# Reordering the queues of three engines around a causal convolution and around a linear-attention stage

## The chip, the core and the metric

One core of one Trainium2 chip runs the whole program. The metric is the device time of one execution in microseconds. TensorE (PE) multiplies 128x128 tiles into PSUM, VectorE (DVE), ScalarE (ACT) and GpSimd (POOL) do the element work, and SyncE (SP) issues most DMAs. Each engine runs its own instructions in the order written; between engines there are only semaphores (`S("name")`): `then_inc` counts up when an instruction is done, `wait_ge` holds the engine's whole queue until the count is reached.

## The reference, cut to what matters

The model is three layers on 256 tokens of width 1024: a gated linear attention plus stick-breaking attention layer, a conformer convolution layer, and a layer with latent attention (MLA), a bidirectional gated scan (HGRN2) and a Fourier mixer; each has a SwiGLU network behind it. The change touches the convolution and the third layer's mixer.

```python
def conformer_conv(h, w_pw1, b_pw1, w_dw, b_dw, ln_g, ln_b, w_pw2, b_pw2):
    a = h @ w_pw1 + b_pw1
    u = a[..., :D_MODEL] * jax.nn.sigmoid(a[..., D_MODEL:])
    u = lax.conv_general_dilated(u, w_dw[:, None, :].astype(u.dtype), window_strides=(1,),
                                 padding=[(CONV_WIDTH - 1, 0)], ...) + b_dw      # 31 taps, by channel
    uf = u.astype(jnp.float32)
    mu = jnp.mean(uf, axis=-1, keepdims=True)
    var = jnp.mean(jnp.square(uf - mu), axis=-1, keepdims=True)
    u = ((uf - mu) * lax.rsqrt(var + EPS) * ln_g + ln_b).astype(h.dtype)
    return jax.nn.silu(u) @ w_pw2 + b_pw2

# latent attention, 4 heads, queries in 2 blocks of 128, 512 keys (256 latent + 256 context)
    s = jnp.einsum('bqhd,bkhd->bhqk', qi, k).astype(jnp.float32) * scale
    pr = jax.nn.softmax(s, axis=-1).astype(v.dtype)
    o = jnp.einsum('bhqk,bkhd->bqhd', pr, v)

# gated scan, forward and backward, chunks of 64
    decay = jnp.exp(jnp.where(causal, bcum[:, :, None] - bcum[:, None], -jnp.inf))
    scores = jnp.einsum('bthk,btshk,bshk->bhts', qc, decay, kc)
    o = jnp.einsum('bhts,bshv->bthv', scores, vc) + jnp.einsum('bthk,bhkv->bthv', qc * jnp.exp(bcum), state)
```

The convolution's layer also needs, for the third layer, the mean square of each context token (`ctx`), and the modulation rows `c @ w_mod`; both are worked in beside it.

## The kernel before, in words

**Weights.** All large weights come as 1 MB units through two raw buffers. A unit is split in two parts so that three matmuls give nearly float32 precision: ACT writes the high part (`hi`, L252), DVE the rest (`lo`, L256), and PE waits for `lo_done`. There are 3 slots: `hi(u)` waits until unit u-3 has been multiplied. SP loads raw unit u once `lo(u-2)` is done. In `feature_unit` one unit is 48 matmuls on PE, three for each of its 16 blocks (L269 to L271).

**Convolution stage.** For each of the 8 channel blocks k, PE multiplies unit k of `w_pw1` (value and gate half) into a PSUM bank. DVE scales it by the norm's factor into PWR (`scaled`, L1877), ACT takes the sigmoid into SIG (L1444), and DVE multiplies both into CU (`gate`, L1884, `cu_done`). SP then copies CU with shifts into U4 with four DMAs (`packed`, L802), and goes on to the next raw unit only behind these. PE runs `conv(k)`: 64 small matmuls (L1009) on U4 and the taps W4, which DVE lays out (`taps_laid`, L1865). PE's order is unit 0, unit 1, unit 2, conv 0, unit 3, conv 1, ..., unit 7, conv 5, conv 6, five sums, conv 7, three sums (L1030). ACT reads each result into HN (`conv_read`, L1437). PWR, SIG and the unit's PSUM bank have two buffers each, U4 has four. `mod_rows` (L691) is one DVE product-and-sum for a modulation row; GpSimd loads the next row's data when it is done.

Then the layer norm: the mean MU (L1456), HN minus MU in four pieces of two blocks (DVE, L1906), their squares in four pieces (ACT, L1459), the sums of squares on PE (L1035), the factor RS (L1463, L1465), scaling, SiLU, and the split for the next product. Between the first sums and the sums of squares PE does `ctx_sums` (L374), ACT `ctx_factor` behind the squares.

**Third layer, attention and scan.** Eight attention rounds i (head i//2, query block i%2). PE: scores(i+2), transposes of the weights PR(i), values of round i-1, and beside them the scan's work: `hg_transpose`, and from round 3 on `hg_level(0, i-3)`. DVE takes the maximum of a round's scores (`ml_max`, L2062), ACT the exponential with its sum (L1620), DVE the reciprocal and the scaling of PR (L2090, L2092). Between these DVE works on the scan: `hg_exclusive` (L2010), `hg_key_exponents(1)` (L1979), `hg_query_exponents` (L2016), `pair_queries` (L2074), `hg_key_sum` and `pair_copy` (L2083). ACT has, in its order of one round, the copy of the transposed weights (L1632), the exponential of round i+2, and `hg_pair_decay`; GpSimd makes the pair exponents when `pair_queries` two levels before is done.

After the rounds come the levels of the second direction. `hg_states(d)` (L2116 to L2126) runs the state recurrence on DVE after PE's `hg_update(d)` (L1195, L1204), `hg_gated_queries(d)` (L2027) makes QF; PE then adds state times QF to the output (L1260, L1265), and after the last masked copies `pair_copy(1, 5)` the products with HI (L1274).

The reused names: `U_PW1`, `U_OUT2` are the numbers of the first units of the convolution's first product and of the third layer's output product.

## Time and profile before

| | us |
|---|---|
| median of 3 runs | 1083.79 (1082.94 to 1084.63) |
| the profiled execution, as timed | 1084.63 |
| its span in the profile | 1082.8 |
| PE busy | 1025.7 (95%) |
| DVE busy | 657.5 (61%) |
| ACT busy | 507.1 (47%) |
| POOL busy | 70.4 (7%) |
| mean DMA rate | 173 GB/s |
| mean granted clock of PE | 0.984 |

Starts of instructions are counted from the start of the span. A busy PE is one that has a matmul in it; a gap of PE in front of an instruction is shown with the engine that ended it. The convolution stage lies from about 336 to 435 us, attention and scan from about 777 to 850 us.

### The profile page before, as it was taken

Reading aid. Unit: us, or ns where it says so; the run is one execution under the profiler, and the core shown is the slowest. Engines: PE = TensorE matmul, PEld = TensorE weight load, DVE = VectorE, ACT = ScalarE, POOL = GpSimd, SP = SyncE. Lnnn points to the kernel's source line nnn. Section 1 sums busy time; section 2 is a strip of 40 time slices with the busy share of each in tenths; the row PEclk is TensorE's granted clock in tenths of the full one; section 3 lists DMA queues with packets and bytes.
Section 4 is the critical chain, followed back from the end, with each engine's and each line's share of the span. In section 5 each row is a group of like instructions: output and inputs, shape, how many; then the busy total and the mean of one; then the engine's idle time right before and its main releaser. Section 6 shows DMA issues by size and latency. Waiting matters only on the chain.

```text
span 1082.8 us, 16431 instructions
## 1 busy us (share of the span) xinstructions
PE 1025.7 (95%) x7060; PEld 889.8 (82%) x7060; DVE 657.5 (61%) x727; ACT 507.1 (47%) x577; POOL 70.4 (7%) x84
## 2 busy tenths in 40 slices
PE   7998989999999997999999998999998879999996
PEld 5996878898988885988888886898557868889886
DVE  5556567676667664677777554352579664554444
ACT  6466455344445425553543443554465444334432
POOL 0000200000000000000000000000237000000000
PEclk9999999999999999999999998999999999999999
DMA  7541447666764773458788554222000435455541
GB/s 266 195 162 73 156 171 264 231 230 230 232 222 149 265 238 120 156 194 285 282 288 287 179 195 171 96 85 110 1 1 2 143 130 193 169 182 194 179 170 40
DMA packets 34046, 187.68 MB, mean 173 GB/s; under 512 B 3777, under 2 KB 8129, under 8 KB 15297
## 3 DMA queue, kind: packets, MB, share of 16 engines
q1 hardware_dynamic: 25920, 155.66, 41.0%
q0 software_dynamic: 7200, 27.27, 7.3%
q10 hardware_dynamic: 864, 3.88, 0.9%
q8 instruction: 46, 0.75, 0.3%
q14 instruction: 16, 0.12, 0.0%
HBM read 181.09 MB, written 1.05 MB: 168 GB/s over the span
## 4 chain that ended last, share of the span: by engine, by line
PE 87%; DVE 5%; ACT 4%; DMA 2%; issue 1%; POOL 0%; SPq 0%; DVEq 0%; ACTq 0%
PE PS L269 13%; PE PS L270 12%; PE PS L271 12%; PE PS L548 11%; PE PS L550 11%; PE PS L549 11%; PE PS L1009 2%; PE PS L561 1%; DMA raw<-wstream 1%; PE PS L298 1%; PE PS L299 1%; PE PS L300 1%; DVE w_lo L256 1%; ACT w_hi L252 1%; PE PS L1224 1%
## 5 line engine op out<-in xcount | busy, mean ns | idle before, releaser
L256 DVE TENSOR_TENSOR w_lo<-raw,w_hi 128x2048 fp32r<-128x2048 f32 x140 | 320.6, 2292 | 211.6 <-ACT w_hi L252 211.6
L252 ACT ACTIVATE w_hi<-raw 128x2048 fp32r<-128x2048 f32 x141 | 269.0, 1910 | 174.0 <-PE PS L271 102.1
L548 PE MATMUL PS<-w_hi,a_hi 128*128 128x512 f32 x528 | 210.6, 399 | 5.7 <-DVE a_lo L477 4.2
L549 PE MATMUL PS<-w_lo,a_hi 128*128 128x512 f32 x528 | 206.8, 392 | 0.0
L550 PE MATMUL PS<-w_hi,a_lo 128*128 128x512 f32 x528 | 206.8, 392 | 0.0
L269 PE MATMUL PS<-a_hi,w_hi 128*128 128x256 f32 (+1 forms) x608 | 187.0, 308 | 15.0 <-DVE a_lo L1915 5.4
L270 PE MATMUL PS<-a_lo,w_hi 128*128 128x256 f32 (+1 forms) x608 | 182.9, 301 | 0.0
L271 PE MATMUL PS<-a_hi,w_lo 128*128 128x256 f32 (+1 forms) x608 | 182.7, 300 | 0.0
L269 PE MATMUL PS<-h_hi,w_hi 128*128 128x256 f32 x528 | 149.8, 284 | 0.4 <-DVE h_lo L711 0.4
L271 PE MATMUL PS<-h_hi,w_lo 128*128 128x256 f32 x528 | 149.7, 284 | 0.0
L270 PE MATMUL PS<-h_lo,w_hi 128*128 128x256 f32 x528 | 149.7, 284 | 0.0
L269 PEld LDWEIGHTS PS<-a_hi,w_hi 128*128 128x128 f32 x608 | 118.2, 194 | 25.0 <-issue 16.3
L270 PEld LDWEIGHTS PS<-a_lo,w_hi 128*128 128x128 f32 x608 | 118.3, 195 | 4.3 <-issue 1.0
L271 PEld LDWEIGHTS PS<-a_hi,w_lo 128*128 128x128 f32 x608 | 118.3, 195 | 3.2
L548 PEld LDWEIGHTS PS<-w_hi,a_hi 128*128 128x128 f32 x528 | 99.8, 189 | 25.7 <-issue 4.6
L550 PEld LDWEIGHTS PS<-w_hi,a_lo 128*128 128x128 f32 x528 | 99.5, 188 | 21.5
L549 PEld LDWEIGHTS PS<-w_lo,a_hi 128*128 128x128 f32 x528 | 99.9, 189 | 18.7
L269 PEld LDWEIGHTS PS<-h_hi,w_hi 128*128 128x128 f32 x528 | 101.4, 192 | 1.7 <-issue 0.5
L270 PEld LDWEIGHTS PS<-h_lo,w_hi 128*128 128x128 f32 x528 | 101.4, 192 | 1.2
L271 PEld LDWEIGHTS PS<-h_hi,w_lo 128*128 128x128 f32 x528 | 101.4, 192 | 0.0
L691 DVE CUSTOM_DVE_ANT_0 MODJ<-modraw,CROW 128x1024 f32<-128x1024 f32 x64 | 77.9, 1217 | 0.4
L640 ACT ACTIVATE h_hi<-PS 128x512 fp32r<-128x512 f32 x33 | 19.7, 596 | 99.1 <-PE PS L561 99.0
(303 smaller groups left out, 1066.1 us busy)
## 6 DMA issues: line engine op xcount, KB each, us to landing
raw<-wstream SPq DMA_DIRECT2D x142, 1024.0 KB, 4.8
modraw<-wmod POOLq DMA_DIRECT2D x48, 512.0 KB, 4.8
U<-CU SPq DMA_DIRECT2D x32, 142.0 KB, 4.1
cst<-cst ACTq DMA_DIRECT2D x1, 1632.0 KB, 9.2
mlw<-mlw ACTq DMA_DIRECT2D x1, 1280.0 KB, 5.4
X<-xT SPq DMA_DIRECT2D x2, 512.0 KB, 5.2
CROW<-crow POOLq DMA_DIRECT2D x1, 1024.0 KB, 5.4
CTX<-ctxT POOLq DMA_DIRECT2D x1, 1024.0 KB, 8.7
```

The lines of the kernel that those rows point to most:

```text
L252: nc.scalar.activation(w_hi[:, slot, :], raw[:, rslot, :], ACT.Copy).then_inc(S("hi_done"), 1)
L256: dve.tensor_tensor(w_lo[:, slot, :], raw[:, rslot, :], w_hi[:, slot, :].bitcast(F32), ALU.subtract).then_inc(S("lo_done"), 1)
L269: nc.tensor.matmul(out, H, xh, start=start, stop=False, **kw)
L270: nc.tensor.matmul(out, H, xl, start=False, stop=False, **kw)
L271: return nc.tensor.matmul(out, L, xh, start=False, stop=stop, **kw)
L298: nc.tensor.matmul(out, xh, wh, start=k == 0, stop=False)
L548: nc.tensor.matmul(out, a_hi[:, k, src, ts], wh, start=k == 0, stop=False, skip_group_check=True)
L549: nc.tensor.matmul(out, a_hi[:, k, src, ts], wl, start=False, stop=False, skip_group_check=True)
L550: i = nc.tensor.matmul(out, a_lo[:, k, src, ts], wh, start=False, stop=k == KT - 1, skip_group_check=True)
L640: nc.scalar.activation(h_hi[:, par_].rearrange("p f t -> p (f t)"), PS[:, bank, :], ACT.Copy)\
L691: dve.tensor_tensor_reduce(out=MODJ, in0=modraw[:, n % 2, :], in1=CROW[:, c, :], scale=1.0, scalar=0.0, op0=ALU.mult, op1=ALU.add, accum_o ...
L1009: i = nc.tensor.matmul(PS[32 * g:32 * g + 32, k % 4, 0:T], W4[:, k % 2, g, q, :], U4[k % 4][:, g, 4 * q:4 * q + T], start=q == 0, stop=q == 7)
```

## The change

Nothing is added to or taken from the arithmetic; two groups of operations change their widths. Four engines' orders are rewritten in two places.

In the convolution stage: ACT's `hi(U_PW1 + 2)` goes from in front of the norm's factor to behind the table load, ahead of the first sigmoid, and each later `hi` from behind its sigmoid to ahead of it. DVE lays out the first two taps ahead of the loop; in the loop `lo` comes first, then `scaled(k + 1)` and `gate(k)`, so a gate waits for the next unit's product; `mod_rows` comes behind the gate. PE does `ctx_sums` ahead of `conv(6)`. The layer norm's subtraction and squares go in two pieces of four blocks, and `ctx_factor` ahead of the squares.

In the third layer: `ml_max(i)` comes at the head of DVE's round i, behind the scan's work of round i-1, where before it stood ahead of it. The multiplication of the output gate by its gain (`hgg`) and `lo(U_OUT2)` move to places ahead of `pair_copy(1, 4)`; `hg_gated_queries(1)` moves behind `hg_states(1)`; PE does `hg_level(1, 4)` ahead of the states' products.

```diff
--- before.py
+++ after.py
@@ -401,7 +401,7 @@
                                              a_hi[:, k, 1, :].bitcast(F32), ALU.add, ALU.subtract)
             i.then_inc(S("act_lo"), 1)
 
-        def folded_act(act, n, before=None, after=None, units=None, last=None):
+        def folded_act(act, n, before=None, after=None, units=None):
             g = prm(FOLDED[n], 0, KT)
             if before:
                 table(before)
@@ -414,8 +414,6 @@
                 i.then_inc(S("norm_hi"), 1)
                 nc.scalar.activation(SQ[:, 2 * j:2 * j + 2, :], X[:, 2 * j:2 * j + 2, :], ACT.Square)\
                     .then_inc(S("norm_sq"), 1)
-            if last is not None:
-                hi(act, last)
             norm_factor(act, n, after)
 
         def folded_lo(dve, n, j):
@@ -1022,6 +1020,7 @@
                     norm_pe(pe, 2)
                 if j >= 2:
                     conv(j - 2)
+            ctx_sums(pe)
             conv(6)
             for k in range(KT):
                 if k == 5:
@@ -1029,9 +1028,8 @@
                 pe.wait_ge(S("cv_read"), k + 1)
                 i = nc.tensor.matmul(PS[:, 6, 0:T], ones, HN[:, k, :], start=k == 0, stop=k == KT - 1)
             i.then_inc(S("ln_sum"), 1)
-            ctx_sums(pe)
             for k in range(KT):
-                pe.wait_ge(S("ln_sq"), k // 2 + 1)
+                pe.wait_ge(S("ln_sq"), k // 4 + 1)
                 i = nc.tensor.matmul(PS[:, 6, T:2 * T], ones, SQ[:, k, :], start=k == 0, stop=k == KT - 1)
             i.then_inc(S("ln_ss"), 1)
             out_units_pe(pe, U_PW2, "cv", 2, 1)
@@ -1248,8 +1246,8 @@
             hg_level(1, 0)
             hg_level(1, 1)
             hg_update(1)
-            hg_level(1, 2)
-            hg_level(1, 3)
+            for l in range(2, 5):
+                hg_level(1, l)
 
             def hg_out(n, h):
                 return PS[half(h % 2), 2 + n % 2, (h // 2) * T + n * 64:(h // 2) * T + n * 64 + 64]
@@ -1265,7 +1263,6 @@
                             nc.tensor.matmul(hg_out(n, h), SX[:, d, n, h * 64:h * 64 + 64],
                                              QF[:, d, h * T + n * 64:h * T + n * 64 + 64],
                                              start=False, stop=False, skip_group_check=True)
-            hg_level(1, 4)
             hg_level(1, 5)
             pe.wait_ge(S("hg_copied"), 13)
             for a in range(2):
@@ -1429,7 +1426,7 @@
             act.wait_ge(S("crow_loaded"), 16)
             nc.scalar.activation(CROW, CROW, ACT.Silu).then_inc(S("crow_done"), 1)
             ffn_act(act, 0, True)
-            folded_act(act, 2, before=LN_EXP, after=SIGMOID, last=U_PW1 + 2)
+            folded_act(act, 2, before=LN_EXP, after=SIGMOID)
 
             def conv_read(k):
 
@@ -1438,15 +1435,14 @@
                     .then_inc(S("cv_read"), 1)
 
             for j in range(N_PW1):
+                hi(act, U_PW1 + j + 2)
+                if j == 1:
+                    ctx_squares(act)
                 act.wait_ge(S("pw_done"), j + 1)
                 if j >= 2:
                     act.wait_ge(S("cu_done"), j - 1)
                 nc.scalar.activation(SIG[:, j % 2, :], PWR[:, j % 2, T:2 * T], ACT.Sigmoid,
                                      bias=prm("bpw1", 8 + j)).then_inc(S("sig_done"), 1)
-                if j:
-                    hi(act, U_PW1 + j + 2)
-                if j == 1:
-                    ctx_squares(act)
                 if j >= 3:
                     conv_read(j - 3)
             for k in range(5, KT):
@@ -1454,11 +1450,11 @@
             table(LN_EXP)
             act.wait_ge(S("ln_sum"), 1)
             nc.scalar.activation(MU, PS[:, 6, 0:T], ACT.Copy, scale=1.0 / D).then_inc(S("ln_a"), 1)
-            for j in range(4):
+            ctx_factor(act)
+            for j in range(2):
                 act.wait_ge(S("ln_d"), j + 1)
-                nc.scalar.activation(SQ[:, 2 * j:2 * j + 2, :], HN[:, 2 * j:2 * j + 2, :], ACT.Square)\
+                nc.scalar.activation(SQ[:, 4 * j:4 * j + 4, :], HN[:, 4 * j:4 * j + 4, :], ACT.Square)\
                     .then_inc(S("ln_sq"), 1)
-            ctx_factor(act)
             act.wait_ge(S("ln_ss"), 1)
             nc.scalar.activation(RS, PS[:, 6, T:2 * T], ACT.Ln, scale=1.0 / D, bias=prm_eps).then_inc(S("ln_a"), 1)
             act.wait_ge(S("ln_a"), 2)
@@ -1880,30 +1876,28 @@
 
             def gate(k):
 
+                if k + 1 < KT:
+                    scaled(k + 1)
                 dve.wait_ge(S("sig_done"), k + 1)
                 dve.scalar_tensor_tensor(CU[:, k, TAPS - 1:TAPS - 1 + T], PWR[:, k % 2, 0:T], prm("bpw1", k),
                                          SIG[:, k % 2, :], ALU.add, ALU.mult).then_inc(S("cu_done"), 1)
 
-            lo(dve, U_PW1 + 2)
+
+            taps_laid(0)
+            taps_laid(1)
+            scaled(0)
             for k in range(KT):
-                scaled(k)
-                if k < 2:
-                    taps_laid(k)
-                else:
-                    mod_rows(dve, 30 + k)
+                lo(dve, U_PW1 + k + 2)
                 gate(k)
-                if k:
-                    lo(dve, U_PW1 + k + 2)
+                mod_rows(dve, 32 + k)
                 if k >= 2:
                     taps_laid(k)
-            mod_rows(dve, 38)
-            mod_rows(dve, 39)
 
             dve.wait_ge(S("cv_read"), KT)
             dve.wait_ge(S("ln_a"), 1)
-            for j in range(4):
-                ks = slice(2 * j, 2 * j + 2)
-                dve.tensor_tensor(HN[:, ks, :], HN[:, ks, :], MU.unsqueeze(1).to_broadcast([P, 2, T]), ALU.subtract)\
+            for j in range(2):
+                ks = slice(4 * j, 4 * j + 4)
+                dve.tensor_tensor(HN[:, ks, :], HN[:, ks, :], MU.unsqueeze(1).to_broadcast([P, 4, T]), ALU.subtract)\
                     .then_inc(S("ln_d"), 1)
             dve.wait_ge(S("ln_a"), 3)
             for k in range(KT):
@@ -2052,10 +2046,6 @@
             dve.tensor_tensor(KPE[:, 0:T], KPE[:, 0:T], KPE[:, T:2 * T], ALU.add).then_inc(S("rope"), 1)
             dve.wait_ge(S("rope"), 5)
             dve.tensor_copy(KPE[:, T:2 * T], CKV[:, 1, T:2 * T]).then_inc(S("rope_done"), 1)
-            dve.wait_ge(S("hg_z"), 1)
-            for a in range(2):
-                i = dve.tensor_scalar(XO[:, 6 + a, :], XO[:, 6 + a, :], prm("hgg", a), None, ALU.mult)
-            i.then_inc(S("hg_g"), 1)
 
             def ml_max(i):
                 dve.wait_ge(S("ml_s"), i + 1)
@@ -2084,15 +2074,13 @@
                                     PS[:, 6 + g % 2, :].rearrange("p (m t) -> p m t", m=8))\
                     .then_inc(S("hg_copied"), 1)
 
-            ml_max(0)
             for i in range(8):
+                ml_max(i)
                 dve.wait_ge(S("ml_exp"), i + 1)
                 dve.reciprocal(MXS[:, 16 + i:17 + i], MXS[:, 8 + i:9 + i]).then_inc(S("ml_rc"), 1)
                 dve.wait_ge(S("ml_rc"), i + 1)
                 dve.tensor_scalar(PR[:, i % 2, :], PR[:, i % 2, :], MXS[:, 16 + i:17 + i], None, ALU.mult)\
                     .then_inc(S("ml_p"), 1)
-                if i < 7:
-                    ml_max(i + 1)
 
                 if i == 0:
                     hg_exclusive()
@@ -2133,19 +2121,23 @@
             pair_copy(0, 6)
             pair_queries(1, 1)
             hg_states(0)
-            hg_gated_queries(1)
             pair_copy(1, 0)
             pair_queries(1, 2)
             pair_copy(1, 1)
             pair_queries(1, 3)
             hg_states(1)
+            hg_gated_queries(1)
             pair_copy(1, 2)
             pair_queries(1, 4)
             pair_copy(1, 3)
             pair_queries(1, 5)
+            lo(dve, U_OUT2)
+            dve.wait_ge(S("hg_z"), 1)
+            for a in range(2):
+                i = dve.tensor_scalar(XO[:, 6 + a, :], XO[:, 6 + a, :], prm("hgg", a), None, ALU.mult)
+            i.then_inc(S("hg_g"), 1)
             pair_copy(1, 4)
             pair_copy(1, 5)
-            lo(dve, U_OUT2)
             mix_split_lo(dve, 1, (0, 1))
 
             dve.wait_ge(S("hg_r"), 1)
```

## Rows read from the trace of the kernel before

**Rows 1.** The page: its line of busy times, the whole span.

```profile
PE 1025.7 (95%) x7060; PEld 889.8 (82%) x7060; DVE 657.5 (61%) x727; ACT 507.1 (47%) x577; POOL 70.4 (7%) x84
```

**Rows 2.** Timeline, convolution's start: start us, length us, engine, line, tiles, [idle before].

```profile
339.80 1.91 ACT L252 ACTIVATE w_hi<-raw 128x2048 fp32r<-128x2048 f32 x1
...
346.92 0.51 ACT L1444 ACTIVATE SIG<-PWR,par 128x256 f32<-128x256 f32 x1
...
342.93 2.29 DVE L256 TENSOR_TENSOR w_lo<-raw,w_hi 128x2048 fp32r<-128x2048 f32 x1
...
347.46 0.49 DVE L1884 SCALAR_TENSOR_TENSOR CU<-PWR,par,SIG 128x256 f32<-128x256 f32 x1
350.43 0.69 DVE L1877 TENSOR_TENSOR PWR<-PS,RS 128x512 f32<-128x512 f32 x1 [2.48 <-PE PS L271]
```

**Rows 3.** Chain of work that ended last, convolution stage: start us, us, what.

```profile
356.14 3.59 PE PS L1009 x64
...
365.68 3.59 PE PS L1009 x64
...
408.02 6.01 DMA U<-CU
414.07 3.66 PE PS L1009 x64
...
419.22 3.45 PE PS L374 x16
422.68 3.47 PE PS L1035 x16
```

**Rows 4.** Timeline of DVE, end of the convolution stage.

```profile
403.88 0.69 DVE L1877 TENSOR_TENSOR PWR<-PS,RS 128x512 f32<-128x512 f32 x1 [3.04 <-PE PS L271]
...
409.16 1.22 DVE L1865 TENSOR_TENSOR W<-cst,par 128x1024 f32<-128x1024 f32 x1
...
420.07 2.50 DVE L1906 TENSOR_TENSOR HN<-HN,MU 128x512 f32<-128x512 f32 x4 [7.17 <-ACT MU L1456]
```

**Rows 5.** Tile U, 367 to 376 us: its four copies, from issue to landing.

```profile
DMA to landing us min/median/max: 4.0/4.2/4.5
```

**Rows 6.** Timeline, attention rounds 0 and 1: DVE, ACT and PE.

```profile
783.86 2.59 DVE L2010 TENSOR_TENSOR GG<-CC,GG 128x2048 f32<-128x2048 f32 x1
...
784.21 0.69 ACT L1620 ACTIVATE PR<-PS,MXS 128x512 f32<-128x512 f32 x1
...
785.52 1.11 PE L1181 MATMUL PS<-cst,KW 128*128 128x128 f32 x4 [1.48 <-ACT KWT L1523]
```

**Rows 7.** Stretches of 1 us: busy time by engine, PE's granted clock (1.00 = 2.4 GHz).

```profile
787.00:788.00 1.00, 1.00 (x2) 0.00 (x0) 0.04 (x1) 0.39 (x1) 0.00 (x0) 0.50 0.00 0
```

**Rows 8.** Timeline, attention rounds 5 to 7 and behind: DVE and PE.

```profile
805.92 0.66 PE L1156 MATMUL PS<-cst,PR 128*128 128x128 f32 x4
...
809.42 0.69 DVE L2062 TENSOR_REDUCE MXS<-PS 128x1 f32<-128x512 f32 x1 [1.78 <-PE PS L1146]
810.03 0.68 DVE L2074 TENSOR_TENSOR KW<-QQ,EX 128x512 f32<-128x512 f32 x1
...
811.45 0.66 DVE L2092 TENSOR_SCALAR PR<-PR,MXS 128x512 f32<-128x512 f32 x1
812.35 1.69 DVE L2074 TENSOR_TENSOR QM<-QQ,EX 128x512 f32<-128x512 f32 x1 [0.23 <-ACT EX L1538]
...
810.40 0.66 PE L1156 MATMUL PS<-cst,PR 128*128 128x128 f32 x4
...
817.88 1.15 PE L1224 MATMUL PS<-KW 128*64 128x64 f32 x32 [1.19 <-DVE KW L2074]
```

**Rows 9.** Timeline, second direction of the scan: DVE and PE.

```profile
828.16 1.60 DVE L2027 TENSOR_TENSOR QF<-QF,QQ 128x1024 f32<-128x1024 f32 x1
...
830.29 2.00 PE L1204 MATMUL PS<-HI,KWT 64*128 64x64 f32 x24
...
836.43 0.80 PE L1260 MATMUL PS<-zero 128*128 128x512 bf16 x2 [2.09 <-DVE SX L2126]
```

## The prediction

> **What bounds the kernel now.** I read the page first: PE is busy for 1025.7 of the span's 1082.8 us [rows 1]. So a reordering can win at most what is left in PE's gaps, and it loses whatever it adds to a gap. Then the chain of waits of the two places that are changed, to see what ends each gap, and last the timelines of DVE, ACT and PE side by side.
>
> In the convolution PE sets the pace: `conv` starts at 356.14 and again at 365.68, a period of 9.54 us, made of one unit (5.8) and one conv (3.6) [rows 3]. DVE sits idle for 3.04 us of each period, waiting for the unit [rows 4]. The end of the stage is another matter. Unit 7 is done at 403.88 [rows 4]; its scaling, a modulation row and the gate follow, SP issues four copies, the last lands 6.01 us after its issue at 408.02, and only then can the last conv start, at 414.07 [rows 3]: 10.2 us behind unit 7. Then come `ctx_sums` (3.45) and the sums of squares (3.47) with nothing between them [rows 3].
>
> In the attention rounds PE is continuous too: from 805.92 to 810.40 is one round, 4.48 us, and the maximum of a round (809.42) waited 1.78 us for its scores [rows 8]. DVE is early there because the maximum is taken ahead of the scan's work, so ACT's exponential runs under that work. Behind the rounds DVE sets the time: PE waits 1.19 us for a pair product at 817.88 [rows 8] and 2.09 us for the last state at 836.43 [rows 9].
>
> **The change part by part.** *Start of the convolution.* `hi(U_PW1 + 2)` runs at 339.80 (1.91 us) under the wait for the norm's sums; the first sigmoid starts at 346.92, right behind the table load, and `lo` of that unit runs at 342.93 (2.29) [rows 2]. Put behind the table load, `hi` runs 346.92 to 348.83 and `lo` to 351.1. Unit 1 is done at about 350.4 [rows 2] and PE's instructions for unit 2 would begin at about 350.1, so PE waits 1.0 us. Behind `lo` come `scaled(1)` (0.6) and `gate(0)` (0.45): CU 0 is ready at 352.15 instead of 347.95 (347.46 + 0.49, [rows 2]). From there to the landing of all four copies takes 1.9 us for the issues (408.02 is the fourth; the first leaves when gate 7 is done at 403.88 + 0.6 + 1.15 + 0.5 = 406.1, for scaling, modulation row, which is as wide as the taps' 1.22, and gate, [rows 2 to 4]) and 4.0 to 6.0 us for the last one [rows 3, 5], so 5.9 to 7.9 us: 358.1 to 360.1. If the queue is as empty as it was for none of these rows, 5 us is the floor, 357.15. Unit 2 ends at 357.0. I take 358.1, as only one other load runs then: conv 0 is 2.0 us later than 356.14; bounds 1.1 and 4.0.
>
> *Inside the loop.* gate(j) now ends 1.1 us behind unit j+1; conv j comes 9.5 us behind that unit. 5.9 to 7.9 us for the copies leave 0.5 to 2.5 us, where there were about 9 us of slack. I cost it at nothing; the cover that does it is one conv and one unit. If the copies take 1 us more than the longest row, each round pays it. The raw loads are queued behind the copies on SP and start 1.1 + 2.6 us behind unit j+1, with 13 us to their first use, so they stay hidden. The moved `hi` and `lo` are also hidden here, in DVE's 3.04 us.
>
> *End of the loop.* This is the largest term. Behind unit 7 DVE has: scaled(7) 0.6, gate(6) 0.45, modulation row 1.2, taps(6) 1.15, `lo` 2.2 (the lengths of [rows 2, 4], less the 0.08 by which neighbours overlap), then gate(7) 0.45: CU 7 is ready 6.1 us behind unit 7, where it was 2.25 (403.88 to 406.1). CU 6, which was long ready, now comes at +1.1. PE: conv 5 to +3.6, `ctx_sums` to +7.1 (they fill the wait), conv 6 when U 6 has landed, +7.0 to +9.0, its end +10.7 to +12.6, five sums of 0.43, conv 7 at the later of +12.9 to +14.8 and U 7's landing, +12.0 to +14.0. Before it was +10.2. The cost is 2.7 to 4.6; I take 3.5, between the ends, since both ends hang on how long the copies take.
>
> *The norm.* `ctx_sums` no longer stand between the two sums, so the squares set the time. Before, PE began the sums of squares at 422.68. The subtraction in four pieces of 0.6 starts at 420.07 [rows 4]; in two pieces of 1.15 the first is ready at 421.2, its squares (about 1 us, an estimate from the 0.69 and 0.49 of half that and a quarter of that width in [rows 2]) at 422.3, and `ctx_factor` fits in between. PE starts at 422.35, waits for nothing after: 0.3 us gained. Bounds: 0 (the squares come later) and 1.3 (as if in small pieces).
>
> Sum of the convolution stage: 2.0 + 3.5 - 0.3 = +5.2; bounds 1.1 + 2.7 - 1.3 = 2.5 and 4.0 + 4.6 = 8.6.
>
> *The maximum behind the scan's work.* Round 0: `hg_exclusive` begins at 783.86 and takes 2.5 us, and ml_max(1), which had ended there, comes behind it [rows 6]. The exponential of round 1 (784.21) moves by 2.5, with it the copy KWT queued behind it on ACT, which releases PE at 785.52 [rows 6]: PE is 2.5 us late. Rounds 1 and 2 have scan work of 2.2 and 1.15 us in front of the maximum too, but there DVE would wait for the scores anyhow.
>
> From round 3 the loop DVE, ACT, DVE is serial: maximum 0.65, exponential with its scale, accumulator and hand-overs 1.1, reciprocal and scaling 0.75, pair_queries 0.6 to 1.0 and pair_copy 0.7 (widths from [rows 8]) make 3.8 to 4.2 us against PE's 4.48. But round 3 has the 1.15 us `hg_key_sum` in it, and on ACT the copy of the transposed weights now stands behind an exponential that is late, as does `hg_chunk_decay(1)`. Carried through round by round, the scaling of round 7 (811.45 before) comes at 815.8, +4.3. Behind it the pair product no longer waits 0.23 us and meets less of GpSimd, and PE's 817.88 becomes about 821.8: +3.9. Bounds: 2.5 if the rounds hide all growth, 5.5 if each of four rounds adds 0.3 more than PE can hide.
>
> *Second direction.* Taking `hg_gated_queries(1)` (828.16, 1.60) away from the front frees DVE, but the next states need `hg_update(1)`, whose last matmuls start at 830.29 and take 2.0 [rows 9]. So the states end 1.2 us earlier. Behind them now stand gated queries (1.2 without GpSimd), a pair_copy and pair_queries (1.2), then PE's level (1,4), 0.95. PE's states' product, which began at 836.43, begins at 836.43 - 1.2 + 1.2 + 1.2 + 0.95 = 838.55. One level less follows it, so the end is +1.1 later. Bounds 0.5 and 2. `lo(U_OUT2)` and the gain fill DVE's wait behind that product: nothing, for `lo` stood behind the last copies and was not waited for.
>
> Sum of the third layer: 3.9 + 1.1 = +5.0; bounds 3.0 and 7.5. Together +10.2, bounds 5.5 and 16.1. Against the profiled execution, 1084.63 us, that is 1094.8. The median of the runs lies 0.84 below that execution, so I forecast 1094.0 us.
>
> **PE's clock.** In the wait at round 0 the clock had fallen: 0.50, the 1.2 GHz level, at 787 to 788, behind a stretch in which PE was busy only in part [rows 7]. A wait that is 2.5 us longer stands at the same place; I take the same loss as before, 1 to 2 us, and no more. The Trainium skill (TensorE: Matmul & The Clock Gate, Part 1) says that a TensorE which waits for data is put back to half rate and its next work starts slow; the trace agrees with it in that stretch. By that rule the longer waits would buy further slow work: that is the third rival below.
>
> **The rivals.**
> *Only the convolution costs.* If PE's round of 4.48 us absorbs the late maxima and the first 2.5 us vanish because the slow stretch falls into the longer wait, the third layer costs 0 to 1: about +5.2, 1089.0. For it: 0.3 to 0.7 us of slack in each round. Against it: that PE waits for KWT in round 0, directly.
> *The copies miss the convs.* Each of the loop's six rounds lacks 0.8 us: +5 more, 1099. For it: a margin of 0.5 us at the longest row. Against it: copies like those of [rows 5] land 3.6 us early.
> *More half-rate work.* Two more stretches like [rows 7], 1.7 us each: +3.4, 1097.4.
> *Faster.* `ctx_sums` (3.45) leave the path between the two sums. If the gates' copies still met their convs and the squares followed at once, that would be worth 3.45, 1080.3. It decides only where conv 7 starts less than 3.45 us later and the squares take no more room than the sums before them; 422.35 against 419.2 says that they do.
> *No difference.* Every late gate and maximum is covered: 1083.8. Against it: the 3.85 us at the end of the loop have nothing left to lie under but `ctx_sums`.
>
> **How the numbers follow.** Forecast 0.50, only the convolution 0.17, missed copies 0.12, more half-rate work 0.12, no difference 0.05, faster 0.04. Time 1094.0; the range goes from just under the second case to just over the fourth, 1088.3 to 1099.5. A difference under 0.2% (2.2 us) is about what cannot be told from none. Slower 0.91, same 0.05, faster 0.04.
>
> **What would show it.** Conv stage: PE waiting about 1 us for w_lo ahead of unit 2; no wait for U in the loop; U released late at conv 6 or 7; conv 7 13 to 15 us behind unit 7; sums of squares directly behind MU. Third layer: the second exponential at +2.5 relative to the first; the scaling of round 7 4 us later relative to round 0; PE waiting for QF or the pair product ahead of the level (1,4). The prediction is wrong if the span between unit 7 and the mean is unchanged, or if PE's gap in front of the L1181 transposes stays at 1.5 us.

## The result and the profile after

The changed kernel takes 1102.1 us (median of four timed runs, 1100.32 to 1104.7) against 1083.47 for the kernel before (four runs): ratio 1.0162, 95% interval 1.0125 to 1.0199. It is slower by 18.6 us, where 10.2 were forecast, and outside the range. The execution that was profiled took 1097.48 us, one of the quick ones of six (1096.35 to 1104.7), so this section reads two profiled executions of the changed kernel: this one, and a second of 1103.4 us (the last experiment), which stands close to the median.

Busy times from the pages of the two executions, whose spans are 1095.7 and 1101.6 us:

```profile
PE 1027.5 (94%) x7056; PEld 889.7 (81%) x7060; DVE 656.5 (60%) x725; ACT 506.8 (46%) x575; POOL 68.6 (6%) x84
...
PE 1030.1 (94%) x7060; PEld 890.9 (81%) x7060; DVE 656.4 (60%) x725; ACT 506.7 (46%) x575; POOL 68.6 (6%) x84
```

The work is that of [rows 1]. PE is busy for 1.8 us more in the first execution and 4.4 in the second, DVE for 1 us less. What grew most is PE's waiting: span less busy time is 57.1 us before, 68.2 and 71.5 after. PE's waits in the first execution by what they wait for (us in all, times, longest), the five of them that the change made or lengthened:

```profile
PE PS L1179 <- ACT KWT L1519: 4.8, 2, 4.6
PE PS L1007 <- DMA U<-CU: 4.3, 3, 2.5
PE PS L1222 <- DVE QM L2064: 3.4, 1, 3.4
PE PS L1033 <- ACT SQ L1456: 3.2, 1, 3.2
PE PS L269 <- DVE w_lo L256: 0.8, 1, 0.8
```

KWT are the scan's transposed keys, which ACT copies behind an exponential; QM are the queries of a pair product. Before, the wait for KWT was 1.5 at the longest [rows 6], the one for U was 0.8 in all, and those for QM at that place, for SQ and for w_lo at unit 2 did not exist. The wait for the last state in [rows 9], 2.1, is gone, and that for the pair product in [rows 8] is 0.7 instead of 1.2.

To compare places, I count the convolution stage from the start of the norm's factor RS (L334) and the third layer from the first maximum. In the kernel before these two, the sums of squares and the states' product are (timeline):

```profile
344.68 0.48 ACT L334 ACTIVATE RS<-PS,epsc 128x256 f32<-128x256 f32 x1 [2.97 <-PE PS L454]
...
422.51 3.62 PE L1035 MATMUL PS<-SQ,cst 128*128 128x256 f32 x16
...
779.53 0.69 DVE L2062 TENSOR_REDUCE MXS<-PS 128x1 f32<-128x512 f32 x1 [0.97 <-PE PS L1146]
...
837.16 3.41 PE L1265 MATMUL PS<-QF,SX 128*64 128x64 f32 x64
```

The changed kernel's convolution stage (timeline; start, length, engine, line, tiles, idle before):

```profile
342.55 0.48 ACT L334 ACTIVATE RS<-PS,epsc 128x256 f32<-128x256 f32 x1 [4.78 <-PE PS L452]
...
349.08 0.39 PE L269 MATMUL PS<-a_hi,w_hi 128*128 128x256 f32 x1 [0.83 <-DVE w_lo L256]
349.55 0.47 DVE L1882 SCALAR_TENSOR_TENSOR CU<-PWR,par,SIG 128x256 f32<-128x256 f32 x1
357.59 3.66 PE L1007 MATMUL PS<-U,W 128*32 128x256 f32 x64 [2.49 <-DMA U<-CU]
...
405.40 0.69 DVE L1873 TENSOR_TENSOR PWR<-PS,RS 128x512 f32<-128x512 f32 x1 [3.09 <-PE PS L271]
411.82 0.48 DVE L1882 SCALAR_TENSOR_TENSOR CU<-PWR,par,SIG 128x256 f32<-128x256 f32 x1
413.49 3.66 PE L1007 MATMUL PS<-U,W 128*32 128x256 f32 x64 [0.88 <-DMA U<-CU]
420.46 3.66 PE L1007 MATMUL PS<-U,W 128*32 128x256 f32 x64 [0.96 <-DMA U<-CU]
426.46 2.36 DVE L1900 TENSOR_TENSOR HN<-HN,MU 128x1024 f32<-128x1024 f32 x2 [11.88 <-ACT MU L1452]
428.83 6.60 PE L1033 MATMUL PS<-SQ,cst 128*128 128x256 f32 x16 [3.22 <-ACT SQ L1456]
```

CU 0 is ready at +7.47 (349.55 + 0.47 - 342.55), and conv 0 starts 7.57 behind it, at +15.04 where it was +11.39. Unit 7 is done at +62.85 (before +59.20): the loop itself adds nothing. Conv 7 starts 15.06 behind unit 7 (before 10.19 [rows 3, 4]). And the sums of squares, 3.62 before, take 6.60: PE stood for 3.22 us in front of them, and what follows runs at the lower of its two clocks, 1.2 GHz (busy time in this stretch by engine, PE's granted clock):

```profile
430.00:432.00 2.00, 2.00 (x7) 1.53 (x6) 0.00 (x0) 0.00 (x0) 0.00 (x0) 0.50 0.00 0
```

How conv 7 comes to be so late is in the chain that ended last (start, us, what):

```profile
399.50 8.14 DMA raw<-wstream
...
407.67 1.92 ACT w_hi L252
...
409.61 0.43 DVE w_lo L256
...
411.82 0.49 DVE CU L1882
...
414.23 6.19 DMA U<-CU
```

The raw load, issued behind the copies of a late gate, is what `hi` waits for, `lo` for `hi`, gate 7 for `lo`, the copies for the gate. CU 7 is ready 6.90 us behind unit 7.

The third layer of the same kernel (timeline):

```profile
787.36 0.69 DVE L2052 TENSOR_REDUCE MXS<-PS 128x1 f32<-128x512 f32 x1 [2.27 <-PE PS L1144]
...
794.84 0.69 ACT L1616 ACTIVATE PR<-PS,MXS 128x512 f32<-128x512 f32 x1
796.16 1.11 PE L1179 MATMUL PS<-cst,KW 128*128 128x128 f32 x4 [4.59 <-ACT KWT L1519]
...
824.01 0.49 DVE L2082 TENSOR_SCALAR PR<-PR,MXS 128x512 f32<-128x512 f32 x1
829.50 1.15 PE L1222 MATMUL PS<-KW 128*64 128x64 f32 x32 [0.73 <-DVE KW L2064]
849.32 1.15 PE L1222 MATMUL PS<-QM,KM 128*64 128x64 f32 x32 [3.40 <-DVE QM L2064]
850.94 2.08 PE L1263 MATMUL PS<-QF,SX 128*64 128x64 f32 x64
```

From the first maximum, the second exponential is 2.80 later than before (784.21 in [rows 6]), PE's transposes 2.81, the scaling of round 7 4.73 (811.45 in [rows 8]), the pair product 3.79 (817.88 there), the states' product 5.95. The last took 3.41 us before and 2.08 here, so that the products with HI are only 3.7 later.

The same places in the second execution of the changed kernel (timeline), and two stretches of it (busy time by engine, then PE's granted clock):

```profile
344.95 0.48 ACT L334 ACTIVATE RS<-PS,epsc 128x256 f32<-128x256 f32 x1 [4.78 <-PE PS L452]
...
360.24 5.35 PE L1007 MATMUL PS<-U,W 128*32 128x256 f32 x64 [2.74 <-DMA U<-CU]
...
425.62 3.66 PE L1007 MATMUL PS<-U,W 128*32 128x256 f32 x64 [1.75 <-DMA U<-CU]
433.99 3.72 PE L1033 MATMUL PS<-SQ,cst 128*128 128x256 f32 x16 [3.21 <-ACT SQ L1456]
...
791.03 0.69 DVE L2052 TENSOR_REDUCE MXS<-PS 128x1 f32<-128x512 f32 x1 [2.27 <-PE PS L1144]
...
857.32 2.81 PE L1263 MATMUL PS<-QF,SX 128*64 128x64 f32 x64
```

```profile
362.00:363.00 1.00, 1.00 (x16) 0.51 (x12) 0.00 (x0) 0.27 (x1) 0.00 (x0) 0.50 0.86 131
...
804.00:806.00 2.00, 2.00 (x8) 1.41 (x8) 0.69 (x1) 0.55 (x2) 0.00 (x0) 0.50 0.00 0
```

Here the sums of squares ran at full clock although PE had stood as long in front of them. Instead the first conv (5.35 for 3.66) and a long part of the first rounds ran at 1.2 GHz. All stretches at 1.2 GHz together, and how long PE was busy in them, for the kernel before and for the two executions:

```profile
sum 34.47, PE 29.65; mean PE 2.97
...
sum 39.73, PE 29.95; mean PE 3.74
...
sum 44.64, PE 36.84; mean PE 3.68
```

Half of PE's busy time there is what the lower clock costs: about 14.8, 15.0 and 18.4 us. In the first execution that is no more than before, only in other places; in the second it is 3.6 more. Set side by side, as differences from the profiled execution of the kernel before:

| us later than before | forecast | 1097.48 us execution | 1103.4 us execution |
|---|---|---|---|
| conv 0 | +2.0 | +3.65 | +3.90 |
| from conv 0 to unit 7 | 0 | 0.0 | +1.69 |
| from unit 7 to conv 7 | +3.5 | +4.87 | +5.69 |
| from conv 7 to the norm's factor | -0.3 | +2.91 | +0.03 |
| first maximum to the products with HI | +5.0 | +3.69 | +7.12 |
| all the rest | 0 | -2.2 | +0.4 |
| span | +10.2 | +12.9 | +18.8 |

Of the -2.2, 2.1 lies ahead of the norm's factor, in front of everything that the change can slow down: the execution of the maximum-only kernel below, whose code up to there is the one before's, reaches its factor at 342.49 too.

### The profile page after: what moved, and what is told of

It is laid out like the page before. It is cut to its first block, busy times and chain, and to the rows that moved or that the text cites. A ratio compares the mean times of both kernels' runs of the same rounds, so it can differ in the third digit from the quotient of the medians.

```text
span 1095.7 us, 16422 instructions
## 1 busy us (share of the span) xinstructions
PE 1027.5 (94%) x7056; PEld 889.7 (81%) x7060; DVE 656.5 (60%) x725; ACT 506.8 (46%) x575; POOL 68.6 (6%) x84
## 4 chain that ended last, share of the span: by engine, by line
PE 84%; DVE 6%; ACT 4%; DMA 3%; issue 1%; SPq 1%; POOL 0%; DVEq 0%; ACTq 0%
PE PS L269 12%; PE PS L270 12%; PE PS L271 12%; PE PS L546 11%; PE PS L547 11%; PE PS L548 11%; DMA raw<-wstream 2%; PE PS L1007 2%; PE PS L559 1%; PE PS L298 1%; DMA U<-CU 1%; ACT w_hi L252 1%; PE PS L299 1%; PE PS L300 1%; DVE w_lo L256 1%
## 5 line engine op out<-in xcount | busy, mean ns | idle before, releaser
L269 PE MATMUL PS<-a_hi,w_hi 128*128 128x256 f32 (+1 forms) x608 | 187.2, 308 | 13.9 <-DVE a_lo L1909 5.0
L269 PEld LDWEIGHTS PS<-a_hi,w_hi 128*128 128x128 f32 x608 | 117.9, 194 | 23.5 <-issue 14.1
```

The source lines that it names most:

```text
L269: nc.tensor.matmul(out, H, xh, start=start, stop=False, **kw)
```

## The experiments

Each was timed in turns with the kernel before on one chip, whose median was 1083.27 for the two parts, the gates and the norm, 1082.99 for the maximum, the gates of their own unit, the last gate and the filled waits of the changed kernel, and 1083.12 for the other four. "Stage" is the time from the start of the first norm's factor to that of the layer norm's (before: 81.49), "third layer" from the first maximum to the products with HI (before: 63.74), both from the profile.

**The convolution's part alone** (all edits of the diff up to the third layer's).

```diff
+            ctx_sums(pe)
             conv(6)
...
+                hi(act, U_PW1 + j + 2)
                 act.wait_ge(S("pw_done"), j + 1)
...
+                if k + 1 < KT:
+                    scaled(k + 1)
                 dve.wait_ge(S("sig_done"), k + 1)
```

> The whole change in the convolution stage, the third layer as before. By the prediction's sizes: +5.2 us (2.5 to 8.6), 1088.7. By the theory formed from the profile after the change: the gates' and copies' lateness costs +8.5 and the sums of squares at the lower clock +3, so +9 to +14, with executions that differ by several us among themselves, as those of the whole change do (8 us). If the spread comes from the third layer instead, the executions here agree within 2 us.

Measured: 1094.06 (1092.67 to 1097.77), ratio 1.0113 [1.0093, 1.0134]; stage 90.75. In this profile the sums of squares ran at full clock.

**The third layer's part alone** (`ml_max`, `hgg`, `lo(U_OUT2)`, `hg_gated_queries(1)`, `hg_level(1, 4)`).

```diff
-            ml_max(0)
             for i in range(8):
+                ml_max(i)
...
             hg_states(0)
-            hg_gated_queries(1)
...
             hg_states(1)
+            hg_gated_queries(1)
```

> The whole change in the third layer, the convolution as before. By the prediction's sizes: +5.0 us (3.0 to 7.5), 1088.5. By the profile after the change: +3.7, as PE's product of the states ran at the full clock there, and executions within 2 us of one another. If the spread of the whole change is born here: executions that differ by 5 us and more.

Measured: 1091.09 (1086.42 to 1091.27), ratio 1.0074 [1.0061, 1.0088]. The two parts, +10.8 and +7.8, add up to the whole, 18.6, within the noise of 1 to 2 us: neither hides the other. The executions were expected within 2 us of one another and lie 4.9 apart. The profiled execution is the 1086.42 one, at a mean granted clock of 0.984, with the third layer at 67.49; the other four have 0.980 to 0.983 and 1090.0 to 1091.3. So part of this kernel's time goes with the clock, which differs between executions of one order.

**Only the late gates**: the orders of ACT and DVE in the convolution's loop; `ctx_sums`, `ctx_factor` and the widths of the norm as before.

```diff
             def gate(k):
+                if k + 1 < KT:
+                    scaled(k + 1)
...
             for k in range(KT):
-                scaled(k)
...
+                lo(dve, U_PW1 + k + 2)
                 gate(k)
-                if k:
-                    lo(dve, U_PW1 + k + 2)
+                mod_rows(dve, 32 + k)
```

> Of the convolution stage only the order of hi, lo, scaled, gate and modulation rows; ctx_sums, ctx_factor and the widths of the norm as before. Prediction's reading: start +2.0, end +3.9 (nothing but sums fills the wait for the last copies), so +5.9 and the norm as before, +6. Theory from the profile: start +3.6 and end +4 to +6, and, as ctx_sums stand in front of the sums of squares and keep PE at work, these run at 3.5 us and not at 6.6: +8 to +10 and little spread. If the spread comes from the copies, it is here as well.

Measured: 1095.53 (1092.06 to 1096.49), ratio 1.0120 [1.0105, 1.0136]. This is more than was expected, and as much as the convolution's part costs as a whole. Its conv 6, with nothing in front of it to fill the wait (timeline of PE):

```profile
414.28 5.35 PE L1007 MATMUL PS<-U,W 128*32 128x256 f32 x64 [5.12 <-DMA U<-CU]
```

The stage is 91.65: conv 7 comes at +79.55, and the norm behind it keeps its 12.1.

**Only the norm**: `ctx_sums` ahead of conv 6, `ctx_factor` ahead of the squares, two pieces for four.

```diff
+            ctx_sums(pe)
             conv(6)
...
-            ctx_sums(pe)
             for k in range(KT):
-                pe.wait_ge(S("ln_sq"), k // 2 + 1)
+                pe.wait_ge(S("ln_sq"), k // 4 + 1)
```

> Of the convolution stage only ctx_sums ahead of conv 6, ctx_factor ahead of the squares, and the norm's two wide pieces. Prediction's reading: ctx_sums lie ahead of conv 6, which has its copies here, so that the last conv starts 2.5 us later (its 0.95 us of waiting is used up), and 0.3 are gained behind it: +2.2. Theory from the profile: the same +2.2, and PE idle for 3 us ahead of the sums of squares, so these may run at the lower clock: +2 to +5.5, with a spread of up to 3 us.

Measured: 1087.83 (1086.09 to 1087.93), ratio 1.0046 [1.0033, 1.0060]: +4.6. Conv 7 is 2.9 later, since `ctx_sums` now stand in front of it and no late copy covers them, and the gap they left is a wait, behind which the sums run in part at 1.2 GHz:

```profile
424.45 5.41 PE L1035 MATMUL PS<-SQ,cst 128*128 128x256 f32 x16 [3.22 <-ACT SQ L1460]
```

With the gates late as well, the same 3.45 us lie under the copies' wait (conv 7 starts 15.7 behind unit 7 in the convolution's part, 16.3 with the late gates alone). That is why 12.3 (gates) and 4.6 (norm) make 10.8 and not 16.9.

**Only the maximum**: `ml_max(i)` at the head of round i, nothing else.

```diff
-            ml_max(0)
             for i in range(8):
+                ml_max(i)
...
-                if i < 7:
-                    ml_max(i + 1)
```

> The kernel before with one edit of the change: ml_max(i) at the head of round i. Theory: this is nearly all of the third layer's cost; the scaling of round 7 comes 4.7 us later relative to the first maximum, PE's last pair product of the rounds 3.8 later, and the longer wait of PE in round 0 leaves it at the lower clock for one stretch more in many executions: +4 to +8, 1087 to 1091. Rival: the moved gated queries and level (1,4) carry a part; then this stays 2 us and more under the kernel with the whole third layer's change (1091.1).

Measured: 1086.76 (1084.63 to 1089.59, nine executions), ratio 1.0033 [1.0021, 1.0045]: +3.8, where the forecast had 3.9 for this term; the +4 to +8 expected here was too much. In its profile the states' product begins 3.9 later than before. PE's wait in round 0 (timeline) is the changed kernel's:

```profile
785.92 1.11 PE L1181 MATMUL PS<-cst,KW 128*128 128x128 f32 x4 [4.59 <-ACT KWT L1523]
```

**Only the second direction's order** (`hg_gated_queries(1)` behind the states, the level (1,4) ahead of their product, gain and `lo(U_OUT2)` between the copies).

```diff
-            hg_gated_queries(1)
...
             hg_states(1)
+            hg_gated_queries(1)
...
             pair_queries(1, 5)
+            lo(dve, U_OUT2)
```

> The kernel before with the third layer's other edits (gated queries behind the states, level (1,4) ahead of the states' product, lo and gain ahead of the last copies), ml_max as before. Prediction's term: +1.1, 1084.3. As the third layer's whole change cost 8.0 and the maximum alone 3.6, additivity would give +4.4, 1087.4; by the profiles (a later product of the states, a wait of PE of 3.4 us ahead of it) it is +1.1 and one stretch at half rate in part of the executions, +1 to +3.

Measured: 1086.00 (1085.6 to 1087.14), ratio 1.0030 [1.0019, 1.0042]: +2.9. In its profile the third layer is 2.8 longer, but 1.35 of that is already there at the scaling of round 7, ahead of anything that was moved past the maximum: the stretch at 1.2 GHz in the first rounds ran from 784 to 791 instead of from 785.5 to 789. The rest, 1.4, is near the 1.1 forecast.

**The changed kernel, gates not held by the next unit**: each gate keeps its place behind `lo` but waits only for its own unit.

```diff
             def gate(k):
-                if k + 1 < KT:
-                    scaled(k + 1)
...
             for k in range(KT):
+                if k:
+                    scaled(k)
                 lo(dve, U_PW1 + k + 2)
                 gate(k)
```

> The changed kernel, but the scaling of unit k stands ahead of lo and gate k, so that a gate no longer waits for the next unit's product. Theory: the copies are then early in the loop; conv 0 no more than 1 us behind the place it had before, no wait for U at conv 6, the last conv 2.5 us later than before instead of 4.9. So 4 to 6 us less than the changed kernel's 1102.1. Rival (the lateness comes from lo and the sigmoid behind hi): nothing gained, 1101 to 1103.

Measured: 1095.76 (1093.93 to 1097.02), ratio 1.0115 [1.0100, 1.0131], 6.3 us less than the changed kernel. End of the loop (timeline of DVE, then of PE):

```profile
407.12 0.69 DVE L1873 TENSOR_TENSOR PWR<-PS,RS 128x512 f32<-128x512 f32 x1 [3.97 <-PE PS L271]
...
409.92 0.48 DVE L1880 SCALAR_TENSOR_TENSOR CU<-PWR,par,SIG 128x256 f32<-128x256 f32 x1
...
420.20 3.66 PE L1007 MATMUL PS<-U,W 128*32 128x256 f32 x64
```

CU 7 is ready 3.3 behind unit 7 instead of 6.9, and conv 7 starts at 13.1 with no wait for U: it now stands behind PE's own queue, `ctx_sums` included. So the gate's wait makes 2.0 of the 4.9 us at the end of the loop; the other 2.9 is the price that the norm-only kernel showed for `ctx_sums`, which comes back once the copies are no longer waited for. The stage is 87.67, 5.3 less than the changed kernel's: 0.4 at conv 0, 2.0 here, and 2.9 since in this execution the sums of squares ran at full clock behind the same wait. Conv 0 is still 3.3 late here, where at most 1 was expected: CU 0 is ready at +6.87, as `lo` still stands ahead of gate 0 and `hi` ahead of its sigmoid.

**The changed kernel, with the last gate ahead of `lo`** (and the last sigmoid ahead of `hi`).

```diff
             for k in range(KT):
-                lo(dve, U_PW1 + k + 2)
+                if k < KT - 1:
+                    lo(dve, U_PW1 + k + 2)
                 gate(k)
+                if k == KT - 1:
+                    lo(dve, U_PW1 + k + 2)
```

> The changed kernel, but in the last round of the convolution's loop gate 7 and its sigmoid stand ahead of lo and hi. By the prediction's sum lo (2.2) is a part of the 3.85 us by which CU 7 is late; but conv 6 and five sums stand in front of the last conv on PE as well, so only about 1.1 us come back: 1100.5 to 1101.5. If CU 7 alone sets the last conv: 2.2 back.

Measured: 1100.85 (1096.4 to 1101.3), ratio 1.0149 [1.0130, 1.0167]; the interval overlaps the changed kernel's. In the profile conv 7 starts 13.9 behind unit 7 instead of 15.1 (15.9 in the second execution of the changed kernel), so taking `lo` away from the last gate alone gives back 1.2: conv 6, `ctx_sums` and five sums stand in front of conv 7 as well.

**The changed kernel, its waits filled**: matmuls of zeros into a bank that is free at each of four places where PE would stand: 24 narrow ones ahead of the sums of squares, 18 behind them, 16 in round 0, 12 ahead of the level (1,4).

```diff
             i.then_inc(S("ln_sum"), 1)
+            for _ in range(24):
+                nc.tensor.matmul(PS[:, 0, 0:T], zero[:, 0:P], zero[:, 0:T], start=True, stop=True)
             for k in range(KT):
                 pe.wait_ge(S("ln_sq"), k // 4 + 1)
```

> The changed kernel with idle PE filled: matmuls of zeros into free PSUM banks (24 of 256 columns ahead of the sums of squares, 18 of 512 behind them, 16 in attention round 0, 12 ahead of level (1,4)). They add PE work of 2.6 + 3.8 + 3.4 + 2.6 us inside waits of 3.2, 5.0, 4.6 and 3.4. If the waits' lower clock is the part that the prediction lacks: sums of squares 3.5 us instead of 6.6, no stretch at half rate behind round 0, 4 to 7 us less than 1102.1. If the clock is not the cause: no gain, or a loss of up to 2.

Measured: 1096.10 (1094.79 to 1099.2), ratio 1.0114 [1.0097, 1.0130]; mean granted clock of its executions 0.987, where the changed kernel has 0.980. It has more for PE to do and is 6.0 us faster. The interval just overlaps the changed kernel's first one (from 1.0125), and lies below that of its repetition (from 1.0147). The profiled execution is the slowest of the four, with conv 0 still at 1.2 GHz. Timeline of PE:

```profile
430.44 2.78 PE L1032 MATMUL PS<-zero 128*128 128x256 bf16 x24
433.82 3.72 PE L1035 MATMUL PS<-SQ,cst 128*128 128x256 f32 x16 [0.60 <-ACT SQ L1466]
...
794.99 3.62 PE L1239 MATMUL PS<-zero 128*128 128x512 bf16 x16
```

**The kernel before, with `ctx_sums` in another gap**: behind the sums of squares, where PE waits 5.0 us for the split; `ctx_factor` ahead of the next norm's factor; gate 7 ahead of its modulation row.

```diff
             i.then_inc(S("ln_sum"), 1)
-            ctx_sums(pe)
...
             i.then_inc(S("ln_ss"), 1)
+            ctx_sums(pe)
```

> The kernel before with ctx_sums behind the sums of squares, in the 5 us in which PE waits for the norm's factor and SiLU, ctx_factor ahead of the next norm's factor, and gate 7 ahead of its modulation row. Theory: work is worth moving into a wait that PE has anyway, and it keeps the clock up: the sums of squares end 2 us earlier (bound by the squares then), the last conv starts 0.8 us earlier, and the next product starts at full clock, 1.5 us: -2.8 to -4.3, 1079 to 1080. Rival (the clock does not depend on the work in the wait): -1.5 to -2.8.

Measured: 1083.09 (1079.24 to 1085.69, twelve executions), ratio 0.9993 [0.9981, 1.0005]: no difference, against 1079 to 1080 expected. Its executions spread over 6.4 us, the quickest at a mean clock of 0.989; the profiled one is among the slowest, at 0.984. Removing 3.45 us of work from between the two sums uncovered what they covered:

```profile
421.94 3.72 PE L1036 MATMUL PS<-SQ,cst 128*128 128x256 f32 x16 [2.26 <-ACT SQ L1461]
```

The mean, the subtraction and the first squares take 2.3 us that ran under `ctx_sums`. From conv 7 to the factor it is 11.16 instead of 12.10, a gain of 0.9, and conv 7 itself came 0.2 later: gate 7 ahead of its modulation row did not bring U 7 sooner in this execution.

**The same with filled waits**: 5 matmuls of zeros behind `ctx_sums`, 6 in round 0, 8 ahead of the states' product.

```diff
                     ml_transpose(i)
+                if i == 0:
+                    for _ in range(6):
+                        nc.tensor.matmul(PS[:, 0, :], zero[:, 0:P], zero, start=True, stop=True)
```

> The same with matmuls of zeros in PE's waits: 5 more behind ctx_sums, 6 in attention round 0 (wait of 1.5 us), 8 ahead of the states' product (2.1 us). If the clock theory holds in the kernel before too: stretches at half rate at 785 and 836 vanish, 2 to 3.5 us less than the kernel without them, 1076 to 1078.5. If not: the same time, or up to 1 us more where the zeros run into the work.

Measured: 1079.79 (1077.3 to 1082.81), ratio 0.9974 [0.9962, 0.9986], the only kernel here that beats the one before. Timeline of PE:

```profile
781.14 1.46 PE L1241 MATMUL PS<-zero 128*128 128x512 bf16 x6
...
832.63 2.08 PE L1274 MATMUL PS<-QF,SX 128*64 128x64 f32 x64
```

The states' product takes 2.08 instead of 3.41, round 7 is scaled 1.6 sooner, and the third layer is 60.63 for 63.75 without the zeros, 3.1 us less, where the medians are 3.3 apart. (The two profiled executions are 5.6 apart; the other 2.5 lie ahead of the convolution, where the two kernels are the same.) The zeros did not make the third layer quicker than it can be without them: in the norm-only kernel, whose third layer is the one before's, it took 60.62, in an execution with no 1.2 GHz in it (busy times of PE, PEld, DVE, ACT, POOL, then the granted clock):

```profile
783.00:846.00 63.00, 55.56 (x752) 41.12 (x752) 51.95 (x71) 39.64 (x78) 34.97 (x26) 1.00 0.01 2
```

So some 3 us of the 63.74 that the forecast built on were the lower clock.

**The changed kernel once more**, for a second profile; there is no edit.

> The changed kernel once more, unchanged, for a second trace and more executions. Theory: the place and the number of stretches at half rate differ from execution to execution, the waits of PE and their releasers do not: conv 0 at +3.4 to +4, last conv 15 us behind unit 7, the scaling of round 7 at +4.7; 1098 to 1104. If the waits themselves differ (copies landing otherwise), the spread comes from the DMAs.

Measured: 1103.37 (1098.44 to 1104.04), ratio 1.0168 [1.0147, 1.0189]; its profiled execution is the one shown above. The waits of PE came back nearly alike (4.8 for KWT, 3.4 for QM, 3.2 for SQ, 5.4 instead of 4.3 for U), but the last conv started 15.9 behind unit 7 and the scaling of round 7 came at +6.7.

## Why the prediction was wrong

The direction, the places and the sequence of causes were right. Two steps failed, and in the execution near the median each is about half of the 8.6 us by which the forecast fell short: that the clock would cost no more than before, and that the late gates' copies and the raw loads behind them would land as early as taken. PE waited 14.4 us longer there than before and was busy for 4.4 us more; the forecast had 10.2, all of it waiting.

**PE's clock: the first step that failed.** "The same loss as before, 1 to 2 us, and no more" did not hold. How much more it was has three measures. PE was busy at 1.2 GHz for 36.8 us in the execution near the median and 29.7 before, which costs 3.6 us more; in the quick one it was 30.0, which costs nothing more. Mean granted clock times span gives (0.020 x 1102) - (0.016 x 1083) = 4.7 us, an upper bound, as it also counts stretches in which PE had nothing to do. And filling the waits with zeros gave back 6.0 us in the changed kernel and 3.3 in the kernel before, 2.7 more. The two filled kernels are still 16.3 apart, so most of the 18.6 is waiting and not clock (their fillings differ in number and place, so this is no exact split). The third rival's mechanism, priced at 3.4, came true on top of the forecast instead of in place of it. By the Trainium skill (TensorE: Matmul & The Clock Gate, Part 1) a wait can put TensorE back to half rate, so that the work behind it starts slow; the trace agrees at the sums of squares of one execution, 6.60 for 3.62, and not at those of the other, 3.72. The same section says that the amount of slow work at a kernel's start varies between runs of one kernel; here it varied in the middle: in one execution the sums of squares paid and in the other conv 0 and the rounds did, behind nearly the same waits. That makes it a cost by expectation and not by place, and the changed kernel spreads over 8 us where the one before spreads over 2 to 4.

**Start of the convolution: +2.0 taken, +3.65 and +3.90 measured.** PE waited 0.83 for w_lo (1.0 forecast) and CU 0 was ready at +7.47, as worked out (352.15 - 344.68). The mis-sized term is the time from the gate to the landing: 7.57, where 5.9 was taken on the ground that only one other load was in flight. The upper bound was 7.9. Two loads were issued beside these copies: the raw unit, at 352.67, and, between the third copy and the fourth, the next modulation row, since `mod_rows` now comes right behind the gate (before, at 358.31):

```profile
351.46 0.53 POOL L2181 DMA_DIRECT2D modraw<-wmod  x1 [23.62 <-DVE MOD L689]
```

Whether this second load is what held the copies up was not tried.

**Inside the loop: nothing, right.** The period stayed 9.54 and no conv between the first and the sixth waited. The 1.69 in the second execution is conv 0 at 1.2 GHz (5.35 for 3.66).

**End of the loop: +3.5 taken, +4.87 and +5.69 measured, bounds 2.7 to 4.6.** This is the second step that failed, with the landing above. Two terms fell short. CU 7 came 6.90 behind unit 7 and not 6.1: "so they stay hidden" was wrong of the raw loads. A load queued on SP behind the late copies lands so late that `hi` and then `lo` wait, and the chain shows it ahead of gate 7. And the last copy took 6.19 (6.8 in the second execution), where the longest row of before had 6.01. Without the gate's wait for the next unit, conv 7 starts with no wait for U at all. PE's own queue was sized right: conv 6 and five sums ended 14.1 behind unit 7 in the first execution, between the 12.9 and 14.8 of the forecast.

**The norm: -0.3 forecast, 0.0 at full clock, +2.9 with the clock fallen.** From the subtraction to the first sums, 2.28 was forecast and 2.37 measured, where the same view has 2.44 before (422.51 - 420.07), so 0.1 was gained; half of the 0.3 was a difference between two views, for the forecast took the 422.68 of the chain. What the forecast left out is that PE now stands for 3.2 us where `ctx_sums` had kept it running.

**The maximum behind the scan's work: +3.9 forecast, +3.8 measured** in the kernel that has only this. In the changed kernel: exponential +2.8 (2.5), scaling of round 7 +4.73 (4.3), pair product +3.79 (3.9). The first is larger because `hg_exclusive` took 3.19 and not 2.59; it lies beside GpSimd's last pair exponent for 1.0 us, where that was 0.4 before.

**The second direction: +1.1 forecast, 1.2 in the profiles** (third layer 66.31 with the maximum alone, 67.49 with both) **and +2.9 by its own median.** In the first execution the states' product began 5.95 later (6.0 forecast) and then took 1.3 us less than before, for it ran at full clock. So the third layer's 3.69 instead of 5.0 is no credit to the forecast: its waits were right and the clock was luck.

**The rivals.** "Only the convolution costs" fell with the maximum's +3.8. "The copies miss the convs" did not come: no conv from 1 to 5 waited. "Faster by `ctx_sums`" was tried by itself: 0.9993, so even with early gates the 3.45 us were not to be had, as 2.3 of them cover the squares' chain. "No difference" is far off.

Put together for the execution near the median, 18.8 - 10.2 = 8.6: start 1.9, end 2.2, conv 0 at 1.2 GHz 1.7, norm 0.3, third layer 2.1 (nearly all of it in the rounds at 1.2 GHz: the scaling of round 7 is 2.0 later there than in the first execution), the rest 0.4.

**What stays open.** Why a given execution loses clock in one place and another in the next, and how much of a copy's 5.5 to 6.8 us is the other transfers in flight (the modulation row's load among them): neither was varied by itself.

## What to carry to other kernels

An order in which a producer waits for the next unit before it hands on this one cost nothing in steady state here and all of its price at both ends, where copies, loads and splits are in series; follow the load queue behind the late copies too, for it returns as a wait of the producer. Work that looks like a burden between two dependent steps may be the cover of a chain nearly as long: read what waits under it before moving it. And where PE is the bound, price each new wait of some microseconds as a gap and, with a chance, once more as slow work behind it; look too how much slow work the baseline already had in its one profiled execution; and try filling the waits with matmuls of zeros.

## What the runs showed of the hardware

- Filling PE's waits with useless matmuls made two kernels faster: 1102.1 to 1096.1 (clock 0.980 to 0.987) and 1083.1 to 1079.8 (0.985 to 0.988).
- The same wait of 3.2 us in front of the sums of squares was followed by 1.2 GHz in one execution (6.60 us for the sums) and by 2.4 GHz in another (3.72).
- The third layer of the kernel before took 63.74 us with two stretches at 1.2 GHz and 60.62 with none.
- A 142 KB copy within SBUF took 6.2 to 6.8 us as the last of four, against 4.0 to 4.5 in [rows 5] and 6.0 at the end of the loop before [rows 3].
